# Norm behind the convolution by halves of the frames, and bf16 matmuls in the pauses of the gated blocks

**Profiler page.** The page is one execution under the profiler, slowest core; times in us unless marked ns, Lnnn a source line. Parts: engine busy times, 40 slices in busy tenths (PEclk is TensorE's granted clock), DMA queues, the critical chain, the costliest instruction groups (busy, mean ns, idle before and its releaser), DMA issues.

```text
span 1424.4 us, 26076 instructions
## 1 busy us (share of the span) xinstructions
PE 1382.8 (97%) x10800; PEld 1331.5 (93%) x10800; DVE 738.4 (52%) x1026; ACT 493.2 (35%) x796; POOL 71.2 (5%) x99
## 2 busy tenths in 40 slices
PE   6999999999999999999999999988999999999998
PEld 5999877779999999999998999977999999999998
DVE  6684568465544334334335889886454434334322
ACT  4321556333333223123123534536343313213111
POOL 5100100001100000000011000000200000000000
PEclk9999999669999999999999999999999999999999
DMA  5423300312232222222221111001322232222321
GB/s 166 153 89 98 124 21 2 123 38 61 88 89 89 89 89 89 89 89 89 89 89 33 60 58 59 30 30 37 89 88 90 88 90 83 95 89 75 103 69 54
DMA packets 104652, 112.96 MB, mean 79 GB/s; under 512 B 3343, under 2 KB 102266, under 8 KB 104315
## 3 DMA queue, kind: packets, MB, share of 16 engines
q1 hardware_dynamic: 102459, 101.43, 22.6%
q0 software_dynamic: 2048, 10.36, 2.1%
q10 hardware_dynamic: 64, 0.02, 0.0%
HBM read 104.58 MB, written 7.21 MB: 78 GB/s over the span
## 4 chain that ended last, share of the span: by engine, by line
PE 88%; DVE 7%; ACT 3%; issue 1%; DMA 1%; POOL 0%; SPq 0%; ACTq 0%; DVEq 0%; POOLq 0%
PE ps L936 71%; PE ps L1249 4%; PE ps L1037 4%; PE ps L921 2%; PE ps L1144 2%; DVE rstd L1436 1%; PE ps L1054 1%; PE ps L1087 1%; PE ps L1071 1%; PE ps L1161 1%; DVE w_l L1342 1%; ACT xn L858 1%; DMA x_rows<-in_x_sample 1%; DVE x_l L1371 1%; ACT w_h L542 1%
## 5 line engine op out<-in xcount | busy, mean ns | idle before, releaser
L936 PE MATMUL ps<-x_h,w_h 128*128 128x272 f32 x1280 | 268.9, 292 | 9.2 <-DVE x_l L1371 7.2
L1342 DVE TENSOR_TENSOR w_l<-w_raw,w_h 128x2048 fp32r<-128x2048 f32 x92 | 211.7, 2302 | 107.0 <-ACT w_h L542 106.9
L936 PE MATMUL ps<-x_l,w_h 128*128 128x272 f32 x1280 | 265.3, 289 | 0.0
L936 PE MATMUL ps<-x_h,w_l 128*128 128x272 f32 x1280 | 264.4, 288 | 0.0
L542 ACT ACTIVATE w_h<-w_raw 128x2048 fp32r<-128x2048 f32 x92 | 175.3, 1905 | 237.4 <-PE ps L936 237.4
L936 PEld LDWEIGHTS ps<-x_h,w_h 128*128 128x128 f32 x1280 | 201.9, 189 | 14.1 <-DVE x_l L1371 9.4
L936 PE MATMUL ps<-xf_l,w_h 128*128 128x272 f32 x1024 | 211.8, 288 | 0.0
L936 PE MATMUL ps<-xf_h,w_h 128*128 128x272 f32 x1024 | 211.1, 288 | 0.0
L936 PE MATMUL ps<-xf_h,w_l 128*128 128x272 f32 x1024 | 210.7, 287 | 0.0
L936 PEld LDWEIGHTS ps<-x_h,w_l 128*128 128x128 f32 x1280 | 202.0, 189 | 0.0
L936 PEld LDWEIGHTS ps<-x_l,w_h 128*128 128x128 f32 x1280 | 201.1, 189 | 0.0
(11 more groups left out here) (242 smaller groups left out, 1663.3 us busy)
## 6 DMA issues: line engine op xcount, KB each, us to landing
w_raw<-in_w_ffn_up SPq DMA_DIRECT2D x32, 1024.0 KB, 5.7
w_raw<-in_w_ffn_down SPq DMA_DIRECT2D x32, 1024.0 KB, 5.2
w_raw<-in_w_in_ab SPq DMA_DIRECT2D x12, 1024.0 KB, 5.2
w_raw<-in_c_w_pw SPq DMA_DIRECT2D x12, 1024.0 KB, 5.2
w_raw<-in_w_out_ab SPq DMA_DIRECT2D x4, 1024.0 KB, 5.7
resid_scratch<-resid POOLq DMA_DIRECT2D x1, 2176.0 KB, 8.1
resid<-resid_scratch POOLq DMA_DIRECT2D x1, 2176.0 KB, 8.9
x_rows<-in_x_prompt SPq DMA_DIRECT2D x4, 512.0 KB, 5.9
```

The costliest lines, as they stand in the source:

```text
L936: ins = pe.matmul(ps[:, 2 * m + t, 0:HALF], a[s][:, k, w], b[:, k, t * HALF:(t + 1) * HALF], start=(k == 0 and q == 0), stop=(k == KT - 1 ...
L1342: dve.tensor_tensor(w_l[s][:], w_raw[:, s], w_h[s][:].bitcast(F32), ALU.subtract).then_inc(w_lo, 1)
```

**Starting point.**

- time, median of 3 runs: 1430.37 us (1430.08 to 1430.99)
- the profiled execution: time, span: 1426.12 us, 1424.4 us
- busy: TensorE matmul, VectorE, ScalarE, GpSimd: 97%, 52%, 35%, 5%
- chain that ended last: PE, DVE, ACT: 88%, 7%, 3%
- mean granted clock of TensorE: 0.978
- one split of a unit's weights: high part on ACT (L542), low part on DVE (L1342): mean 1905 ns, 2302 ns

**Task.**

```python
def gla_chunk(S, inp):
    """S_t = diag(a_t) S_{t-1} + k_t^T v_t ;  o_t = q_t S_t."""
    ...
    attn = jnp.einsum('bihd,bjhd,bijhd->bhij', q, k, decay)
    o = jnp.einsum('bhij,bjhv->bihv', attn, v) + jnp.einsum('bihd,bhdv->bihv', q * jnp.exp(b), S)
    S_new = jnp.exp(b_last)[..., None] * S + jnp.einsum(
        'bjhd,bjhv->bhdv', k * jnp.exp(b_last[:, None] - b), v)

def conv_module(xn, buf, w1, b1, w_dw, b_dw, ln_g, ln_b, w2, b2):
    u = xn @ w1 + b1
    u = u[..., :D_MODEL] * jax.nn.sigmoid(u[..., D_MODEL:])
    full = jnp.concatenate([buf.astype(u.dtype), u], axis=1)
    y = depthwise_conv(full, w_dw) + b_dw               # width 31, causal
    y = jax.nn.silu(layer_norm(y, ln_g, ln_b))          # over the 1024 channels
    return y @ w2 + b2, full[:, -(CONV_W - 1):]
```

**Change tried.** The GLA blocks get bursts of bf16 matmuls ahead of the outputs of each block and after the transposes of the decayed keys, and the PSUM banks of those transposes move so that bank 4 is free. The norm behind the convolution and the first unit of the following projection (`by_halves`) run by two halves of the columns (288 and 288, of which 288 and 256 are frames); the bf16 burst behind the sum of squares shrinks from 70 to 24; one copy of cached rows goes from DVE to ACT.

```diff
 (GLA, TensorE)
+            if d:
+                pe.wait_ge(ob_ready, 2 * d - 1)
+            keep_clock(6, 4)
             pe.wait_ge(picked, 2 * d + 2)
...
             ins.then_inc(kd_T, 1)
+        keep_clock(24, 4)
         pe.wait_ge(kd_rows_ready, 2)
...
 (norm, ScalarE)
+        def cv_deviation(c):
+            act.wait_ge(cv_var, KT * (c + 1))
+            act.activation(rstd[:, cv_half(c)], sum_ps(1, CH)[:, c, :], ACT.Sqrt, bias=eps[:, 0:1]).then_inc(cv_std, 1)
+        for j in range(2 * KT):
+            c, k = j // KT, j % KT
+            act.wait_ge(cv_centred, j + 1)
+            if j >= 4:
+                act.wait_ge(cv_var, j - 3)
+            act.activation(cv_sq_of(j), cv[:, k, cv_half(c)], ACT.Square).then_inc(cv_sq, 1)
+            if j == KT + 4:
+                cv_deviation(0)
+        cv_deviation(1)
+        for j in range(2 * KT):
+            c, k = j // KT, j % KT
+            act.wait_ge(cv_norm, j + 1)
+            if j >= 3:
+                act.wait_ge(cv_lo, j - 2)
+            for to, of in cv_frames(c):
+                ins = act.activation(xn[:, j % 3, to], cv[:, k, of], ACT.Silu, scale=vecs[:, V_LNG + k:V_LNG + k + 1],
                                      bias=vecs[:, V_LNB + k:V_LNB + k + 1])
             ins.then_inc(cv_silu, 1)
-            act.activation(x_h[:, k, :], xn[:, k % 3, :], ACT.Copy).then_inc(xh_ready, 1)
+            act.wait_ge(cv_silu, j + 1)
+            act.activation(x_h[:, k, cv_span(c)], xn[:, j % 3, cv_span(c)], ACT.Copy).then_inc(cv_hi, 1)
...
 (norm and first unit, TensorE)
-        for k in range(KT):
-            keep_clock(8 if k == 0 else 2, 0)
-            pe.wait_ge(cv_sq, k + 1)
-            mean_of(sum_ps(1, CW // 2), sq[:, k % 2, :], mean_d, CW // 2, k == 0, k == KT - 1).then_inc(cv_var, 1)
-        keep_clock(70, 0)
-        project(U_PW2, 4, x_h, x_l, X_PW2)
+        for j in range(2 * KT):
+            c, k = j // KT, j % KT
+            keep_clock(8 if j == 0 else 2, 0)
+            pe.wait_ge(cv_sq, j + 1)
+            pe.matmul(sum_ps(1, CH)[:, c, :], mean_d[:], cv_sq_of(j), start=(k == 0), stop=(k == KT - 1))\
+                .then_inc(cv_var, 1)
+        keep_clock(24, 0)
+        by_halves(U_PW2, 0, x_h, x_l, lambda t, k: pe.wait_ge(cv_lo, t * KT + k + 1))
+        unit(U_PW2, 0, 1, x_h, x_l)
...
+        def by_halves(u0, s, xh, xl, ready):
+            pe.wait_ge(w_lo, u0 + s + 1)
+            for m in range(2):
+                pe.wait_ge(slot_free[m], tile0(u0 + s) // 2)
+            for t in range(2):
+                for k in range(KT):
+                    ready(t, k)
+                    for m in range(2):
+                        w = slice(m * P, (m + 1) * P)
+                        for q, (a, b) in enumerate(((w_h, xh), (w_h, xl), (w_l, xh))):
+                            ins = pe.matmul(ps[:, 2 * m + t, 0:HALF], a[s][:, k, w], b[:, k, t * HALF:(t + 1) * HALF],
+                                            start=(k == 0 and q == 0), stop=(k == KT - 1 and q == 2))
+                        if t == 1 and k == KT - 1:
+                            ins.then_inc(gemm_done, 1)
...
 (norm, VectorE)
+        for c in range(2):
+            dve.wait_ge(cv_std, c + 1)
+            own(dve.reciprocal(rstd[:, cv_half(c)], rstd[:, cv_half(c)]))
+            for k in range(KT + 1):
+                if k < KT:
+                    y = cv[:, k, cv_half(c)]
+                    dve.tensor_tensor(y, y, rstd[:, cv_half(c)], ALU.mult).then_inc(cv_norm, 1)
+                if k >= 1:
+                    j = c * KT + k - 1
+                    dve.wait_ge(cv_hi, j + 1)
+                    l, src, h = (a[:, n, cv_span(c)] for a, n in ((x_l, k - 1), (xn, j % 3), (x_h, k - 1)))
+                    dve.tensor_tensor(l, src, h.bitcast(F32), ALU.subtract).then_inc(cv_lo, 1)
```

More of the change, by code:

```diff
@@ L54 @@
 FFN_ORDER = [("up", 0)] + [s for c in range(1, NF) for s in (("up", c), ("down", c - 1))] + [("down", NF - 1)]
-X_MIX0, X_CAT, X_FFN0, X_MIX1, X_PW2, X_FFN1 = (8 * n for n in range(6))
+X_MIX0, X_CAT, X_FFN0, X_MIX1, X_FFN1 = (8 * n for n in range(5))
 V_MIX, V_FFN, V_B1, V_BDW, V_LNG, V_LNB, V_B2, V_GB, V_ON, V_QG, V_KG = 0, 16, 32, 48, 56, 64, 72, 80, 82, 83, 84
@@ L128, in hybrid_kernel @@
     small = sb(ctx, "small", [P, 16])
+    no_use = sb(ctx, "no_use", [P, 1])
     with ExitStack() as over:
@@ L272, in hybrid_kernel @@
                          "cv_var", "cv_std", "cv_norm", "cv_silu"))
+    cv_hi, cv_lo = sem("cv_hi"), sem("cv_lo")
     y_ready, y_T, y_stage = sem("y_ready"), sem("y_T"), sem("y_stage")
@@ L293, in kd_bank, with kd_last @@
     def kd_bank(n):
-        return 6 - 2 * n
+        return 6 - n
+    def kd_last(n):
+        return ps[0:DEC, 7, n * P:(n + 1) * P]
     G_K, G_CK, G_VB, G_END = 5, 10, 12, 17
@@ L321, in hybrid_kernel, with cv_half, cv_frames, cv_span @@
     block = ctx.enter_context(nc.Block())
+    CH = CW // 2
+    def cv_half(c):
+        return slice(c * CH, (c + 1) * CH)
+    def cv_frames(c):
+        if c == 0:
+            return ((slice(0, CH), slice(0, CH)),)
+        return ((slice(CH, SEQ), slice(CH, SEQ)), (slice(SEQ, TOK), slice(SEQ + PAD, SEQ + PAD + DEC)))
+    def cv_span(c):
+        return slice(0, CH) if c == 0 else slice(CH, TOK)
+    def cv_sq_of(j):
+        return sq[:, j // 2 % 2, cv_half(j % 2)]
     def as_rows(v):
@@ L704, in _ @@
                            ACT.Copy)
-            act.activation(kd_rows[0:DEC, TT, n * P:(n + 1) * P], ps[0:DEC, src + 1, 0:P], ACT.Copy)\
+            act.activation(kd_rows[0:DEC, TT, n * P:(n + 1) * P], kd_last(n), ACT.Copy)\
                 .then_inc(kd_rows_ready, 1)
@@ L844, in _ @@
         act.activation(ccn[:, 0, :], flat(0)[0:PAD, :], ACT.Copy).then_inc(slot_free[0], 1)
-        for k in range(KT):
[L846 to L858, removed]
+        act.wait_ge(gemm_done, tile0(U_PW2))
+        act.activation(ccn[:, 1, :], flat(1)[0:PAD, :], ACT.Copy).then_inc(slot_free[1], 1)
@@ new lines, in _ @@
+        act.activation(no_use[:], eps[:], ACT.Sqrt)
+        def cv_deviation(c):
[9 more added lines that the diff above has]
+                cv_deviation(0)
@@ L859, in _ @@
+        cv_deviation(1)
[6 more added lines that the diff above has]
+                ins = act.activation(xn[:, j % 3, to], cv[:, k, of], ACT.Silu, scale=vecs[:, V_LNG + k:V_LNG + k + 1],
                                      bias=vecs[:, V_LNB + k:V_LNB + k + 1])
             ins.then_inc(cv_silu, 1)
-            act.wait_ge(cv_silu, k + 1)
@@ L1178, in _ @@
                 M = width(c)
-                dst = ps[0:M, kd_bank(n), c * P:(c + 1) * P] if c < TT else ps[0:M, kd_bank(n) + 1, 0:P]
+                dst = ps[0:M, kd_bank(n), c * P:(c + 1) * P] if c < TT else kd_last(n)
+                if n and c == TT:
+                    pe.wait_ge(kd_rows_ready, 1)
                 ins = pe.transpose(dst, kd[:, n, frames(c)], ident[:])
             ins.then_inc(kd_T, 1)
+        keep_clock(24, 4)
         pe.wait_ge(kd_rows_ready, 2)
@@ L1284, in _ @@
         add_mean(KT // 2 - 1, 0)
-        add_mean(KT // 2 - 1, 1, stop=True).then_inc(cvmean, 1)
+        pe.wait_ge(conv_ready, KT + 1)
+        for c in range(2):
+            pe.matmul(sum_ps(0, CH)[:, c, :], mean_d[:], cv[:, KT - 1, cv_half(c)], start=False, stop=True)\
+                .then_inc(cvmean, 1)
         pe.wait_ge(slot_free[0], tile0(U_PW2) // 2)
-        for k in range(KT):
-            keep_clock(8 if k == 0 else 2, 0)
-            pe.wait_ge(cv_sq, k + 1)
-            mean_of(sum_ps(1, CW // 2), sq[:, k % 2, :], mean_d, CW // 2, k == 0, k == KT - 1).then_inc(cv_var, 1)
-        keep_clock(70, 0)
-        project(U_PW2, 4, x_h, x_l, X_PW2)
+        for j in range(2 * KT):
[7 more added lines that the diff above has]
+        unit(U_PW2, 0, 1, x_h, x_l)
+        with pe.Fori(1, 2) as i:
+            for s in range(2):
+                unit(U_PW2, i, s, x_h, x_l)
         def last_down(u, h, l):
@@ L1775, in _ @@
         glu_conv(KT // 2 - 1, 1)
[L1777 to L1790, removed]
+        for c in range(2):
+            dve.wait_ge(cvmean, c + 1)
+            for k in range(KT):
+                y = cv[:, k, cv_half(c)]
+                dve.scalar_tensor_tensor(out=y, in0=sum_ps(0, CH)[:, c, :], scalar=-1.0, in1=y, op0=ALU.mult,
+                                         op1=ALU.add).then_inc(cv_centred, 1)
+        for c in range(2):
+            dve.wait_ge(cv_std, c + 1)
+            own(dve.reciprocal(rstd[:, cv_half(c)], rstd[:, cv_half(c)]))
+            for k in range(KT + 1):
+                if k < KT:
+                    y = cv[:, k, cv_half(c)]
+                    dve.tensor_tensor(y, y, rstd[:, cv_half(c)], ALU.mult).then_inc(cv_norm, 1)
[4 more added lines that the diff above has]
+                    dve.tensor_tensor(l, src, h.bitcast(F32), ALU.subtract).then_inc(cv_lo, 1)
         dve.wait_ge(stored, 16 * 8)
```

**Estimate beforehand.** The prediction took TensorE at 1.2 GHz to bound the gated blocks, and VectorE's picks once the clock stays at 2.4 GHz. Its sum was 1430.4 - 13 (blocks) + 2 (norm by halves) = 1419 us, range 1413 to 1433.

**Outcome.** The edit hardly moved the run time (-0.41%).

The changed kernel took 1418.49 us in the median of 20 executions (1416.46 to 1433.17), the kernel before 1429.11 us in the median of 20 (1422.24 to 1432.35). The ratio, which is taken over all executions and not from the two medians, is 0.9959 with a 95% interval of 0.9941 to 0.9978, so the change is faster by 0.4%. The profiled executions have spans of 1415.3 and 1424.4 us.

The account below looks back on a forecast made before the run.

Parts of the forecast that it names:

- The clock and the time of the blocks: GLA blocks: with the clock kept at 2.4 GHz they take 37 to 39 us instead of 51.4, 13 us saved.
- What sets the pace of the blocks then: GLA blocks: VectorE's picks, about 3.1 us a block with all its work; TensorE's old work 28 us, bursts about 7.
- The second pause: Silu of four tiles on ScalarE inside the GLA blocks: the clock could fall again midway, leaving the kernel at 1425 us.
- The norm by halves: Norm behind the convolution: silu some 2 us earlier, ScalarE ending 3 us later, next unit starting 1 to 2 us later.
- a perhaps: Projection behind the split norm: its next unit starts 1 to 2 us later, perhaps at a lowered clock.
- the 2 in the sum: Norm behind the convolution and its projection's first unit: 2 us added to the kernel's time.
- 1430.4 - 13 + 2: Whole kernel: 1430.4 us, less 13 for the GLA blocks, plus 2 for the norm by halves, gives 1419 us.

**Why the prediction was right, and where it was not.**

The main cause of the measured outcome is the clock of the GLA blocks. With the pause ahead of the blocks filled by 24 bf16 matmuls and six more in every block, TensorE ran at 2.4 GHz through all ten blocks of the profiled execution, and they took 39.1 us instead of 51.4; the mean clock says the same of 12 of the 20 executions. Undoing parts shows that it takes both kinds of burst: with only the 24 ahead of the blocks they took 46.5 us and the kernel 1424.7, with only the six in every block 56.7 us and 1432.2, slower than before. The bursts need two moved PSUM banks, and these were never run without them.

**The clock and the time of the blocks: right.** The prediction read that TensorE was busy throughout at 1.2 GHz, that the same matmuls took 1.78 us before the pause and 3.25 behind it, and forecast 37 to 39 us at the higher clock, 13 saved. Measured were 39.1 us and 12.3 saved. In the kernel before, TensorE was busy for 50.3 of the 51.4 us, with fp32 matmuls on 64 rows, and the granted clock stayed at 0.50 to the end. With only the six per block, the clock stood at 1.00 from 263 us, behind the first burst. The Trainium skill, "TensorE: Matmul & The Clock Gate", section "What's actually happening", says that the throttled clock is the default and that activity releases it. This case agrees only in part: 50 us of what the profile counts as busy did not release it.

**What sets the pace of the blocks then: wrong.** The prediction had VectorE's picks set it, with TensorE's old work at 28 us and the bursts at 7, so 35 in all. The 35 us were right (34.9 busy), but they, and not the picks, are most of the time. VectorE was busy for 25.8 of the 39.1 us, and TensorE waited for picks only three times, 3.5 us in all, at the two blocks of 32 frames; with 0.5 us for a state that gives the 39.1. So the range of 37 to 39 us was nearly met for another reason than the one given.

**The second pause: right in kind, too small in size.** The prediction named the silu of four tiles as a pause in which the clock could fall midway, "that would leave 1425". With the bursts alone (the norm as before), in an execution of 1433 us, it fell there, behind waits of 1.27 and 1.45 us. In the change itself, 8 of 20 executions have a lower mean clock and take 1426.7 to 1433.2 us; that they lose it at the same place is inferred, as none of them was profiled. They come out above 1425 since the bursts go on at half the clock, 1.46 us each instead of 0.83: with the bursts the blocks took 53.5 us in such an execution, with only the 24, where the clock falls in the same place, 46.5. The pause is ScalarE's: a table load of 1.28 us and silu of 2.02. With 22 more bf16 matmuls in it, all six executions stayed under 1418.5 us and the ratio was 0.9925, where unchanged odds would give six of six in 5 of 100 cases. The same waits stood in the profiled execution of the change that kept its clock. The Trainium skill, "ScalarE: Activation LUTs", section "What ACT_TABLE_LOAD costs", states 1283 ns for such a load. The trace agrees with 1.28 us for the load; the drain of some 1380 ns that the page adds is in no row here, as silu starts 0.02 us behind the load.

**The norm by halves: right in direction, the cost too small.** The prediction had it as no gain: silu begins 2 us earlier, VectorE's second reciprocal holds ScalarE, ScalarE ends 3 us later, the next unit starts 1 to 2 us later. Counted from the mean's matmul, silu began 1.5 us earlier (17.6 instead of 19.1 us), ScalarE finished the high parts 5.7 us later (38.5 instead of 32.8), and the next unit started 3 us later (43.4 instead of 40.4). Three things hold it up. Silu of the first half waited from 956.3 to 960.15 us for the root of the second half and a table load of 1.28 us, which the prediction did not have. ScalarE then waited 2.88 us between the halves, and TensorE 3.15 there. And TensorE waited 3.44 us ahead of the next unit. The clock fell in both of TensorE's pauses, which the prediction had as a perhaps; up to the second MLP the stage cost 3.7 us instead of the 2 in the sum. That the burst behind the sum of squares is shorter (24 instead of 70) was not tested apart.

**What the prediction did not have: the pace of all other projections.** Its sum, 1430.4 - 13 + 2, took it that stages untouched by the diff keep their time. They don't. In lines that the diff above leaves out, the change allocates a tile of one column, for a dummy call of the root, ahead of the inputs of the projections, and shifts what lies behind. The first MLP's 2976 matmuls went from 373.7 to 370.4 us, 125.56 to 124.45 ns each at the same clock. The kernel before with that one unused tile added took 1424.2 us against 1428.5, ratio 0.9972. This outweighs what the norm by halves costs: the norm by halves with its tile, without any burst in the blocks, took 1426.7 us, 2.5 more than the tile alone. Which tile's address matters, and by what mechanism, stays open.

**The total came out right partly by luck.** 1419 was predicted and 1418.5 measured, but errors cancel in it. The norm cost 1.7 us more than assumed and the blocks, with their pause ahead (+0.9) and a fall of the clock behind them (+1.6 to the output projection), gave 9.8 net of it instead of 13; the pace of the first MLP gave 3.3 us that were in no term. These are differences of the two profiled executions, 9.1 us apart; the one before was among the faster of its kind (1426.1 against a median of 1429.1) and had the fast pace in the second MLP. And the median stands for one of two groups: had three more of the 20 executions lost the clock, it would lie above 1426 us. The 0.4% of the ratio is half of the 0.8% that 1419 against 1430 means, because eight of 20 are in the slower group.

**What to carry to other kernels.**

Look for stretches in which TensorE is fully busy at half the clock: they look saturated and are not. Filling the pause ahead of them brought part of the gain here (51.4 to 46.5 us), bursts within them as well the rest (39.1). A filling should cover every pause of the stretch, also the one that another engine makes with one long operation; where the clock fell all the same, each further burst cost 1.46 us instead of 0.83, and the blocks of the two such executions with bursts in every block that were profiled took 53.5 and 56.7 us, longer than without bursts. When a chain of norm and projection is split in halves, look at the order of each engine's program: here the first silu stood behind the second root, the second reciprocal behind the first half's low parts, and the next weights behind both halves. Whether moving these ahead makes the split pay was not tried. And when an untouched stage changes its pace, suspect the addresses that an added tile has moved, and time the tile alone.

**What the runs showed of the hardware that was not expected.**

- An unused tile of one column (4 bytes a partition) ahead of the matmuls' inputs changed the mean distance of fp32r matmuls of 272 columns from 125.56 to 124.45 ns with the granted clock at 1.00, and the kernel's time by 0.3%. At the old addresses the pace varied from stage to stage and between profiles (first MLP 372.0 or 373.7 us for 2976 matmuls, second MLP 340.5, 342.0 or 343.5 us for 2736); at the new ones it was 370.4 and 340.5 in all four profiles.
- With TensorE busy 30.5 of 31 us with small fp32 matmuls the clock stayed at 0.50, and in another kernel it stayed so for 37 us in which six bursts of six bf16 matmuls stood. In the same execution it had stood at 1.00 behind one such burst in the first block.
- Behind two waits of 1.27 and 1.45 us with 0.3 us of matmuls between, the clock fell in one profiled execution (1433.3 us) and stayed at 1.00 in another with waits of 1.26 and 1.45 (1417.0 us). By their mean clocks, 12 of 30 executions of the two kernels with both kinds of burst are of the first sort.
